# Five of eleven down-projection weight pieces of the second feed-forward block fetched later

**Profile.** One profiled execution on the slowest core, in us unless ns is written; L12 is line 12 of the kernel. 1 busy time (PEld: TensorE's weight loads), 2 busy tenths in 40 slices (PEclk: granted clock), 3 DMA queues, 4 the chain that ended last, 5 costly groups with the idle time before them and its releaser, 6 DMA issues.

```text
span 1335.4 us, 20282 instructions; the slowest of 8 cores (1329.6 to 1335.4 us)
## 1 busy us (share of the span) xinstructions
PE 1264.3 (95%) x7501; PEld 596.1 (45%) x7501; DVE 535.8 (40%) x980; ACT 421.1 (32%) x739; POOL 198.4 (15%) x394
## 2 busy tenths in 40 slices
PE   2699999999999999899999999999999999899997
PEld 1344444444454444344444444444445444344443
DVE  3136616873565653112342212243155565521122
ACT  3242111433555433112341111233455644211111
POOL 3010102330221121002220000112011211200000
PEclk9999999999999999899999999999999999999999
DMA  9996999856344469773558656202533145997111
GB/s 176 173 203 104 165 174 150 143 103 119 49 88 88 88 110 166 136 158 110 173 142 157 126 98 110 48 1 48 95 49 65 33 86 94 168 158 132 42 48 64
DMA packets 32089, 148.16 MB, mean 111 GB/s; under 512 B 3274, under 2 KB 8567, under 8 KB 20344
## 3 DMA queue, kind: packets, MB, share of 16 engines
q0 software_dynamic: 26128, 129.64, 55.0%
q1 hardware_dynamic: 5864, 17.22, 3.6%
HBM read 258.36 MB, written 8.40 MB: 200 GB/s over the span
## 4 chain that ended last, share of the span: by engine, by line
PE 87%; DMA 8%; DVE 2%; issue 1%; ACT 1%; POOL 1%; ACTq 0%; DVEq 0%; POOLq 0%; another core or an unknown queue 0%
PE psall L592 23%; PE psall L568 16%; PE psall L573 16%; PE psall L703 10%; PE psall L661 7%; DMA RING<-w_gu 6%; PE psall L722 4%; PE psall L750 3%; PE psall L675 2%; DMA R<-w_adat 2%; PE psall L785 2%; PE psall L761 2%; PE psall L545 1%; PE psall L755 1%; ACT R L965 1%
## 5 line engine op out<-in xcount | busy, mean ns | idle before, releaser
L592 PE MATMUL psall<-R 128*128 128x512 bf16 x1408 | 307.5, 379 | 0.0
L568 PE MATMUL psall<-HT,RING 128*128 128x512 bf16 x928 | 222.6, 383 | 11.9 <-DMA RING<-w_gu 10.4
L1098 DVE TENSOR_TENSOR R<-SG,psall 128x512 bf16<-128x512 f32 x136 | 93.4, 687 | 338.3 <-PE psall L573 321.5
L573 PE MATMUL psall<-HT,RING 128*128 128x512 bf16 x928 | 219.8, 380 | 0.0
L592 PEld LDWEIGHTS psall<-R 128*128 128x128 bf16 x1408 | 137.1, 98 | 161.8
L890 ACT ACTIVATE SG<-psall 128x512 f32<-128x512 f32 x136 | 81.2, 597 | 369.8 <-PE psall L568 351.0
L703 PE MATMUL psall<-HT,RING 128*128 128x512 bf16 x640 | 149.0, 382 | 4.8 <-DMA RING<-w_gu 4.4
L568 PEld LDWEIGHTS psall<-HT,RING 128*128 128x128 bf16 x928 | 91.1, 99 | 123.4 <-issue 16.7
L573 PEld LDWEIGHTS psall<-HT,RING 128*128 128x128 bf16 x928 | 91.0, 98 | 110.5 <-issue 1.9
L965 ACT ACTIVATE R<-psall 128x1024 bf16<-128x1024 f32 x101 | 101.5, 1022 | 64.2 <-PE psall L761 42.1
L1115 DVE TENSOR_TENSOR XH<-psall,GG 128x1024 f32<-128x1024 f32 x32 | 39.2, 1225 | 140.0 <-ACT SG L901 139.9
(11 more groups left out here) (141 smaller groups left out, 1072.7 us busy)
## 6 DMA issues: line engine op xcount, KB each, us to landing
RING<-w_gu POOLq DMA_DIRECT2D x53, 1024.0 KB, 9.7
R<-w_down POOLq DMA_DIRECT2D x44, 512.0 KB, 24.3
RING<-w_in POOLq DMA_DIRECT2D x10, 1024.0 KB, 9.7
RING<-w_adat POOLq DMA_DIRECT2D x8, 1024.0 KB, 13.9
out<-X SPq DMA_DIRECT2D x16, 512.0 KB, 2.6
R<-w_adat POOLq DMA_DIRECT2D x6, 1024.0 KB, 16.4
R<-w_gu POOLq DMA_DIRECT2D x5, 1024.0 KB, 71.5
X<-x POOLq DMA_DIRECT2D x8, 512.0 KB, 36.9
```

The costliest lines, as they stand in the source:

```text
L568: ins = e.matmul(PS[bG][:], lhsT=rb[:, k, jj * 128:(jj + 1) * 128], rhs=HT[:, k, tb * 512:(tb + 1) * 512], start=(k == 0), stop=(k == 7))
L573: ins = e.matmul(PS[bU][:], lhsT=rb[:, k, 256 + jj * 128:256 + (jj + 1) * 128], rhs=HT[:, k, tb * 512:(tb + 1) * 512], start=(k == 0), sto ...
L592: ins = e.matmul(PS[b0 + hh][:], lhsT=AT[:, t // 4, j, (t % 4) * 128:(t % 4 + 1) * 128], rhs=WD[:, j, hh * 512:(hh + 1) * 512], start=(j = ...
L1098: e.tensor_tensor(out=AT[:, tb, g % 11 * 2 + jj, :], in0=SG[:, i % 2, :], in1=PS[(i % 3) * 2 + 1][:], op=ALU.mult).then_inc(*done("mul", h ...
```

**Starting point.**

| what | before |
|---|---|
| median of 3 runs (lowest to highest) | 1341.66 us (1338.84 to 1462.48) |
| the profiled execution's own time; its span on the slowest core | 1336.98 us; 1335.4 us |
| TensorE busy with matmuls | 1264.3 us, 95% of the span |
| chain of work that ended last | TensorE 87%, DMA 8% (gate/up groups into RING 6%) |
| fetches of gate/up groups into RING, whole program | x53, 1024 KB each, median 9.7 us to landing |
| fetches of down-projection pieces, whole program | x44, 512 KB each, median 24.3 us to landing |
| fetches into RING, 1100 to 1255 us | 8.0 / 8.8 / 21.7 us to landing (shortest / median / longest) |

**Reference program.**

```python
def swiglu(h, w_gate, w_up, w_down):
    return (jax.nn.silu(h @ w_gate) * (h @ w_up)) @ w_down

def sandwich(x, y_fn, g_pre, g_post, shift, scale, gate, weight):
    h = rms_norm(x, g_pre) * (1.0 + scale[:, None, :]) + shift[:, None, :]
    y = rms_norm(y_fn(h), g_post)
    return x + weight * gate[:, None, :] * y

# x: 2048 x 1024 per sequence; w_gate, w_up: 1024 x 2816; w_down: 2816 x 1024
x = sandwich(x, lambda h: swiglu(h, w_gate1, w_up1, w_down1), ..., 0.5)   # first block
x = sandwich(x, lambda h: hybrid_mixer(h, ...), ..., 1.0)                 # mixer
x = sandwich(x, lambda h: swiglu(h, w_gate2, w_up2, w_down2), ..., 0.5)   # second block
```

**Patch.** The plan issues pieces 0 to 5 only. Pieces 6 to 10 are issued in `gu`, each right behind the ring fetch that follows the end of group 10, 11, 12, 13 and 14. No arithmetic changes.

```diff
@@ -329,7 +329,7 @@
-            for q in range(11):
+            for q in range(6):
                 step("pool", ("wd", q), 0.7, [("pv", n - 1)], 4)
                 step("dma", ("wdin", q), 2.8, [("wd", q)])
@@ -1491,7 +1491,7 @@
             mixer(hf)
-            gu(hf, 1, {})
+            gu(hf, 1, {NFIRST + 3 + i: 6 + i for i in range(5)})
             for t in range(TPH):
```

**Forecast.** TensorE was taken to bound the kernel (95% busy). 10 us lost to late fetches against 7 us gained gave plus 3 us on fast runs near 1339: 1342 us, likely between 1333 and 1349.

**After the run.** New time over old: 1.004, so close to no change.

| what | before | after |
|---|---|---|
| median of 9 runs each (lowest to highest) | 1339.41 us (1336.06 to 1462.48) | 1345.42 us (1343.82 to 1551.05) |
| ratio after to before, 95% interval | | 1.004 (1.0026 to 1.0054) |
| the profiled execution's span, slowest core | 1335.4 us | 1343.3 us |

The highest times belong to disturbed executions, which the ratio leaves out. By the ratio the change costs 0.4%, about 5.4 us.

What follows compares the result with a forecast made beforehand.

Steps and rivals of the forecast that it cites:

- The first half's stop goes: First half, TensorE's 5.27 us wait for a late gate/up group: with five pieces fewer ahead it lands in time, 7 us gained.
- The second half's stop in the mixer stays: Second half, 4.38 us wait for a group issued behind only four pieces, which the change leaves there: nothing gained.
- The backlog grows 2.4 us a group: Behind groups 10 to 14, fetch plus piece need about 9.3 us per 6.9 us of matmuls; fourth and fifth fetches come late.
- The slack: Spare time of a gate/up fetch behind groups 10 to 14: needs 8.8 us, has 13.8, so 5 us, gone by the third group.
- The 9.3 us for a fetch and a piece: Behind groups 10 to 14: DMA time claimed for one ring fetch and one piece together, 1.5 MB, against 6.9 us of matmuls.
- 5 us in each half for the late fetches: Fourth and fifth fetches late by some 4.5 us in all, perhaps a slow restart too: 5 us each half, 10 in both.
- a slow restart, put at about 1 us: After the late fetches' stops in each half, TensorE perhaps resumes slowly, adding about 1 us.
- +3 us: Whole kernel: net forecast change, 10 us lost in both halves against 7 us gained, on fast runs near 1339 us.
- The way to the other side: Fetches queue faster than reckoned, so late groups cost nothing and the second half's stop shrinks too: about 1330 us.

**Why the prediction was right, and which terms were off.**

The main cause, outright: four of the five moved pieces stand ahead of a gate/up fetch in the one queue of GpSimd, and a fetch and a piece together need about 9.4 us of a full DMA where TensorE gives them 6.9 us. On the profiled core the five fetches that are now followed by a piece landed 9.8, 12.2, 14.6, 17.1 and 19.8 us after their issue, and a fetch has 13.1 us until its group is due. That costs 6.0 us in the second half (the stretch from the first gate matmul behind the mixer to the first down-projection matmul went from 82.88 to 88.90 us, median of the cores) and 6.8 us in the first, where the removal of the old stop pays it back (89.75 to 89.65 us; 82.88 us is that stretch without any stop). The kernel went from 1339.41 to 1345.42 us, ratio 1.004 (1.0026 to 1.0054). Two runs separate the halves: with the change in the first half alone the kernel took 1340.24 us (ratio 1.0006, 0.9996 to 1.0015), in the second half alone 1345.63 us (1.0048, 1.0036 to 1.006).

1. **The first half's stop goes, worth 7 us.** Right. The stop of 5.27 us with its restart cost 89.75 - 82.88 = 6.9 us, and it is gone after the change: the fetch that it waited for landed 8.7 us after its issue instead of 18.3 (profiled cores).
2. **The second half's stop in the mixer stays, since only later pieces are taken away.** Right. All eight cores wait there before (3.6 to 4.5 us) and after (3.0 to 5.4 us). When, besides the change, no piece was let ahead of that fetch, it landed after 9.7 us instead of 21.9, the stop was gone on all cores, and the kernel took 1340.14 us: 5.3 us less than with the change alone. So there was time to win at the mixer's end, but the change takes away pieces behind that fetch, not ahead of it.
3. **The backlog grows 2.4 us a group and the fourth and fifth fetch come late.** The growth is right: 2.4 to 2.7 us a group. The slack is not: the prediction had 5 us of it (a fetch of 8.8 us, 13.8 us of time) and let it run out at the third group without a stop there. On the profiled core the first of the five fetches took 9.8 us already, and from the issue, which comes 0.7 us after TensorE is through with the group that held the buffer, 13.1 us are left. So the slack was 3.3 us, and the third group is late by 1.58 us in the second half. The 9.3 us for a fetch and a piece hit the 9.4 measured partly by luck. The row behind it, the DMA busy 0.95 of the time at 167 GB/s from 1180 to 1200 us, was read as gate/up fetches alone, but it held remains of the pieces too: from 1176 to 1200 us that core moved 4.03 MB, and its three fetches are 3.15 MB. With the five pieces gone from the mixer's end the same window has 0.82 at 146 GB/s. And 1.5 MB at that row's own rate, 167 GB/s over 0.95, would take 8.9 us.
4. **5 us in each half for the late fetches.** Too small: 6.0 and 6.8 us. The smaller slack works in that direction, and a slow restart, put at about 1 us, took 1.5 us. The sum 6.0 + 6.8 - 6.9 gives +5.9 us in place of +3; the kernel's time is 6.0 us longer by the medians and 5.4 us by the ratio, inside the range.
5. **The way to the other side: late groups cost nothing and the mixer's stop shrinks.** It did not happen: the mixer's stop stayed, and the DMA's share was 1.01 to 1.03 in the late stretch, at 161 to 173 GB/s, so there was no faster rate to be had.

That it is the order was tried directly. With the same five pieces issued behind the last gate/up fetch of the half, so that no gate/up fetch of the half stood behind them, the kernel took 1333.91 us (ratio to before 0.9968, 0.9956 to 0.998) and the stretch took 82.88 us in both halves. The last fetch then landed after 9.7 us with five pieces open behind it.

The Trainium skill, page "DMA: Bandwidth & Descriptors", section "Queues, rings and completion order", says, where it treats the queues of SyncE and ScalarE, that each DMA engine takes the descriptors of a ring in ring order. The landings here, 9.7 us with the pieces behind and 19.8 us with pieces ahead, show the same for whole fetches in GpSimd's queue. The same page, section "Measured (HBM→SBUF, 128 partitions, SWDGE, issued from GpSimd)", gives a core about 358 GB/s when both cores of a memory domain stream. The weights are read as float32 and kept as bfloat16, so a fetch and a piece read 3 MB; an estimate from the page's figure is 8.8 us for the two, and the trace has about 9.4 us.

**What to carry to other kernels.**

A transfer that is not urgent belongs behind the last urgent one in its queue, not between urgent ones: five pieces between the fetches cost 6 to 7 us a half, the same five behind the last one nothing but 0.3 to 3.4 us in all at the place where they are used. Before moving transfers into a stretch that looks free of waits, set the bytes per step against the DMA's rate there (here 0.82 busy with the fetches alone) and follow the backlog to the last step: the first late transfer came only at the third step. And when transfers are taken out of a place with a late fetch, look at which of them stand ahead of it in the queue; those behind it change nothing: the mixer's late fetch landed after 21.7 us before the change and 21.9 us after it. What the two remedies give together, the five pieces behind the last fetch of the half and none ahead of the mixer's last one, was not tried.

**What the hardware showed beyond expectation.**

How slowly TensorE restarts is not told by the length of the stop alone. With the change, on the profiled core, after a stop of 2.06 us eight matmuls took 3.39 us, with the granted clock at 0.83 over the 10 us around it, a mean of the two levels 1.2 and 2.4 GHz; after one of 2.35 us they took the usual 1.89 us; after 2.56 us again 3.39 us. On another core of the same execution (core 0, at 1236.30 us) a stop of 3.39 us was followed by the usual 1.89 us. With the change in the second half alone, stops of 2.26 and 2.39 us passed without a slow restart too. What sets it apart these runs do not tell. On the profiled core each of the two slow restarts behind the mixer cost 1.5 us in its first eight matmuls (3.39 against 1.89 us).
